# Second pass of the value projection moved behind the last outputs, and the next stage's first operands loaded one stage earlier

### What is the reference?

```python
def s5_mixer(u, ...):                      # state-space mixer, 32 groups of 16 channels
    ...
    y = jnp.einsum('ghp,bsgp->bsgh', cm, h).real + d_skip * uf
    y = jax.nn.gelu(y.reshape(B, S, D_SSM))
    y = y * jax.nn.sigmoid(y @ w_glu + b_glu)
    return y, h_last.real, h_last.imag

def mem_kv(mem, g_mem, w_k, w_v):          # keys and values of the memory tokens
    m = rmsnorm(mem, g_mem)
    return (m @ w_k).reshape(...), (m @ w_v).reshape(...)

def layer(...):
    z = rmsnorm(x, g_mix) @ w_in
    y_pool, new_hist = pool_mixer(z[..., :D_POOL], ...)
    y_ssm, hr, hi = s5_mixer(z[..., D_POOL:], ...)
    x = x + jnp.concatenate([y_pool, y_ssm], axis=-1) @ w_out
    ...                                    # cross attention over mk, mv, then the MLP
```

### Which lines change?

The outputs of groups 8 to 23 carry one slice at every odd group (16 to 23); slices 24 to 31, the second pass of the values, run behind the last outputs and the transposes of the tails. Those transposes use the PSUM of the injections instead of that of the memory pass. w_glu is loaded and split, and the first four y blocks are loaded, in the mixers' stage, into memory that holds over to the next; its SyncE program no longer waits for the last pass's stores (the next stage waits for them where it overwrites their buffer).

```diff
         def slice_with_output(g):
-            return 8 + g // 2 if g < 8 and g % 2 else 16 + (g - 8) // 3 * 2 + (g - 8) % 3 if g >= 8 and (g - 8) % 3 < 2 else None
+            return 8 + g // 2 if g < 8 and g % 2 else 16 + (g - 9) // 2 if 8 <= g < 24 and g % 2 else None
...
# SyncE, mixers
+                sp.wait_ge(inj_mm, PAIRS)
+                sp.dma_start(glu_raw, io["w_glu"][0].rearrange("(k p) n -> p k n", p=P)).then_inc(between.glu_in, 16)
                 store_outputs(2)
                 store_outputs(3)
                 sp.wait_ge(last_ok, 4)
...
-                sp.wait_ge(kv_st, 16 * sum(PASS_STORES))
+                sp.wait_ge(late_st, STEP // 2 * 16)
+                sp.wait_ge(stored, 7 * STEP // 2 * 16)
+                sp.wait_ge(pooled_ok, 8)
+                for i in range(4):
+                    sp.dma_start(between.v[:, i], scr["y"][:, :, 2 * i:2 * i + 2].rearrange("m p j c -> p m (j c)")).then_inc(between.gate_in[i], 16)
                 sp.wait_ge(kT_st, 4 * 16)
                 sp.wait_ge(pool_st, 9 * 16)
-                sp.wait_ge(late_st, STEP // 2 * 16)
-                sp.wait_ge(stored, (4 + 7 * STEP // 2 + 2) * 16)
+                sp.wait_ge(ends_st, 6 * 16)
...
# ScalarE, mixers
-                    if slice_with_output(g) in (23, 31):
-                        memory_pass(slice_with_output(g) // KD)
+                    if slice_with_output(g) == 23:
+                        memory_pass(2)
...
+                act.wait_ge(between.glu_in, 16)
+                act.wait_ge(pooled_ok, 8)
+                nc.scalar.activation(between.glu[:, 0], glu_raw, ACT.Copy).then_inc(between.glu_hi, 1)
+                memory_pass(3)
...
# VectorE, mixers
                 windows(7)
+                dve.wait_ge(between.glu_hi, 1)
+                nc.vector.tensor_tensor(between.glu[:, 1], glu_raw, between.glu[:, 0].bitcast(F32), ALU.subtract).then_inc(between.glu_lo, 1)
...
# TensorE, mixers
-                pe.wait_ge(kv_ok, 8)
+                pe.wait_ge(inj_ok, PAIRS)
                 for m in range(4):
-                    nc.tensor.transpose(kv_ps[0:STREAMS * HIST, 0, m * P:(m + 1) * P], own[:, m, STREAMS:P], ident[:])
+                    nc.tensor.transpose(inj_ps[0:STREAMS * HIST, 0, m * P:(m + 1) * P], own[:, m, STREAMS:P], ident[:])
...
                 ins.then_inc(last_tr, 1)
+                memory_slices(24, 32)
...
# next stage: SyncE
-                sp.dma_start(glu_raw, io["w_glu"][0].rearrange("(k p) n -> p k n", p=P)).then_inc(glu_in, 16)
-                load_block(0)
-                load_block(1)
                 sp.dma_start(bias[:], ...).then_inc(bias_in, 16)
                 for k in range(4):
                     sp.dma_start(raw[:, k], w[k]).then_inc(raw_in[k], 16)
                 load_pools(0)
-                load_block(2)
-                load_block(3)
+                sp.wait_ge(between.kv_st, 6 * 16)
                 for k in range(4, KD):
                     sp.dma_start(raw[:, k], w[k]).then_inc(raw_in[k], 16)
...
# next stage: ScalarE, VectorE, TensorE
-                act.wait_ge(glu_in, 16)
-                nc.scalar.activation(glu_hi, glu_raw, ACT.Copy).then_inc(gluhi_ok, 1)
                 block_half(0)
...
-                dve.wait_ge(gluhi_ok, 1)
-                for k in range(4):
-                    nc.vector.tensor_tensor(glu_lo[:, k], glu_raw[:, k], glu_hi[:, k].bitcast(F32), ALU.subtract).then_inc(glulo_ok, 1)
...
-                pe.wait_ge(glulo_ok, 4)
+                pe.wait_ge(glulo_ok, 1)
                 gate_products(0)
```

More of the change, by code:

```diff
@@ L710, in _, with __init__, hold_scale, hold_values @@
                                     tap_products(q // 2)
-def mixers_memory_and_pools(nc, outer, io, scr, phase, memT, steps):
+class Between:
+    COLUMNS = 12288
+    MORE = 4 * 4 * 2 * NC
+    def __init__(self, nc, lasting, base):
+        sem = lambda n: lasting.new("be_" + n)
+        at = lambda name, column, shape, dt: nc.alloc_sbuf_tensor_at("between_" + name, [P, *shape], dt, offset=base + 4 * column)
+        self.weights = at("weights", 0, [KD, D], F32)
+        self.glu, self.v = at("glu", 8192, [2, 4, DP], F32R), at("v", 12288 + KD, [4, 4, 2 * NC], F32)
+        self.glu_in, self.glu_hi, self.glu_lo, self.gate_in = sem("glu_in"), sem("glu_hi"), sem("glu_lo"), [sem(f"gate_in{i}") for i in range(4)]
+        self.kv_st = sem("kv_st")
+        self.h = at("h", 8192, [4, KD, P], F32)
+        self.rawkv = at("rawkv", 0, [2, 2, D], F32)
+        self.q_first = at("q_first", 0, [2, KD, P], F32)
+        k, q = at("k", 4096, [2, KD, MEM], F32R), at("q", 8192, [2, 2, KD, P], F32R)
+        self.k_hi, self.k_lo = (k[:, l] for l in range(2))
+        self.q_hi, self.q_lo = (q[:, l] for l in range(2))
+        self.g_in, self.w_q_in, self.h_in = sem("g_in"), [sem(f"w_q_in{k}") for k in range(KD)], [sem(f"h_in{i}") for i in range(4)]
+        self.k_in, self.v_in, self.khi, self.klo = (sem(n) for n in ("k_in", "v_in", "khi", "klo"))
+        self.q_in, self.qhi, self.qlo = [sem(f"q_in{i}") for i in range(2)], sem("qhi"), sem("qlo")
+        self.sk_in = [sem(f"sk_in{i}") for i in range(2)]
+    def hold_scale(self, g_query):
+        self.g_query = g_query
+    def hold_values(self, v_halves):
+        self.v_hi, self.v_lo = (v_halves[:, l] for l in range(2))
+def mixers_memory_and_pools(nc, outer, io, scr, phase, memT, steps, between):
     sem = lambda n: outer.new("s3_" + n)
@@ L728, in mixers_memory_and_pools @@
         HW = HC + STREAMS
+        kv = sb("kv", [P, 2, 512])
+        ext = sb("ext", [P, 2, EX, HW])
+        sums = sb("sums", [P, 2, EX - 1, HW])
+        toep = sb("toep", [P, 2, QG, 2 * P])
         ident = sb("ident", [P, P])
@@ L732, in mixers_memory_and_pools @@
         outm = sb("outm", [P, 2, 2, 2, STEP + 1, SG])
-        toep = sb("toep", [P, 2, QG, 2 * P])
         ha = sb("ha", [P, 2, PAIRS, NC])
@@ L744, in mixers_memory_and_pools @@
         wring = sb("wring", [P, WR, 512])
-        kv = sb("kv", [P, 2, 512])
         kT = sb("kT", [P, 2, MEM])
-        ext = sb("ext", [P, 2, EX, HW])
-        sums = sb("sums", [P, 2, EX - 1, HW])
         pooled = sb("pooled", [P, STEP, HW])
@@ L759, in mixers_memory_and_pools @@
         tail = sb("tail", [P, 4, HIST])
-        tails, tailp = hist, wring[0:HIST, 0]
+        tails, tailp = hist, sb("tailp", [HIST, DP])
+        glu_raw = injT[:].rearrange("p a b c n -> p (a b c n)").rearrange("p (k n) -> p k n", k=4)
         inj_ps = ps("inj", [P, 2, 512])
@@ L774, in mixers_memory_and_pools @@
         w_in, w_free = [sem(f"w_in{i}") for i in range(WR)], sem("w_free")
-        kv_ok, kT_tr, kT_ok, kv_st, kT_st = sem("kv"), sem("kT_tr"), sem("kT"), sem("kv_st"), sem("kT_st")
+        kv_ok, kT_tr, kT_ok, kv_st, kT_st = sem("kv"), sem("kT_tr"), sem("kT"), between.kv_st, sem("kT_st")
         ext_in = [sem(f"ext_in{i}") for i in range(2)]
@@ L779, in mixers_memory_and_pools @@
             sem(n) for n in ("hist_tr", "hist", "cnt", "pooled", "pool_mm", "pool", "pool_st"))
-        tail_tr, tail_ok, late_st = sem("tail_tr"), sem("tail"), sem("late_st")
+        tail_tr, tail_ok, late_st, ends_st = sem("tail_tr"), sem("tail"), sem("late_st"), sem("ends_st")
         LEFT = lambda s: HC if s % 2 == 0 else HW
@@ L886, in _ @@
                 for part, name in enumerate(("new_ssm_re", "new_ssm_im")):
-                    sp.dma_start(io[name + "_s"][0].rearrange("b (q t) s -> (b q) (t s)", t=2), last[:, part]).then_inc(stored, 16)
-                    sp.dma_start(io[name + "_p"][0, 0].rearrange("(q t) s -> q (t s)", t=2), lastp[:, part]).then_inc(stored, 16)
+                    sp.dma_start(io[name + "_s"][0].rearrange("b (q t) s -> (b q) (t s)", t=2), last[:, part]).then_inc(ends_st, 16)
+                    sp.dma_start(io[name + "_p"][0, 0].rearrange("(q t) s -> q (t s)", t=2), lastp[:, part]).then_inc(ends_st, 16)
                 sp.wait_ge(tail_ok, 2)
-                sp.dma_start(io["new_pool_s"][0].rearrange("b e c -> e b c"), tails[:]).then_inc(stored, 16)
-                sp.dma_start(io["new_pool_p"][0, 0], tailp[:]).then_inc(stored, 16)
-                sp.wait_ge(kv_st, 16 * sum(PASS_STORES))
+                sp.dma_start(io["new_pool_s"][0].rearrange("b e c -> e b c"), tails[:]).then_inc(ends_st, 16)
+                sp.dma_start(io["new_pool_p"][0, 0], tailp[:]).then_inc(ends_st, 16)
+                sp.wait_ge(late_st, STEP // 2 * 16)
[3 more added lines that the diff above has]
+                    sp.dma_start(between.v[:, i], scr["y"][:, :, 2 * i:2 * i + 2].rearrange("m p j c -> p m (j c)")).then_inc(between.gate_in[i], 16)
                 sp.wait_ge(kT_st, 4 * 16)
                 sp.wait_ge(pool_st, 9 * 16)
-                sp.wait_ge(late_st, STEP // 2 * 16)
-                sp.wait_ge(stored, (4 + 7 * STEP // 2 + 2) * 16)
+                sp.wait_ge(ends_st, 6 * 16)
             @block.gpsimd
@@ L996, in _ @@
                 act.wait_ge(tail_tr, 1)
```

(33 more changed lines are left out.)

### What does the profiler show before the change?

The page is one execution under the profiler, slowest core; times in us unless marked ns, Lnnn a source line. Parts: engine busy times, 40 slices in busy tenths (PEclk is TensorE's granted clock), DMA queues, the critical chain, the costliest instruction groups (busy, mean ns, idle before and its releaser), DMA issues. The chain is left out here.

```text
span 2847.8 us, 36169 instructions
## 1 busy us (share of the span) xinstructions
PE 2657.1 (93%) x14103; PEld 2332.6 (82%) x14103; DVE 1429.0 (50%) x2275; ACT 987.0 (35%) x1816; POOL 91.0 (3%) x197
## 2 busy tenths in 40 slices
PE   7998796999899899799589999999989999999998
PEld 6887564888789877688489999999978888888887
DVE  5873462433311455366466666667744444544444
ACT  4331222332322344344256555556631112221211
POOL 0003000000000000000000000000000000000001
PEclk9999998999999999899799999999999999999999
DMA  5444985344443543477853474374363333623332
GB/s 163 125 136 137 262 205 175 133 160 167 162 137 93 193 143 134 174 283 287 307 173 119 155 248 140 119 256 147 120 236 104 90 103 93 218 86 96 85 81 67
DMA packets 374628, 449.48 MB, mean 158 GB/s; under 512 B 83773, under 2 KB 315517, under 8 KB 371964
## 3 DMA queue, kind: packets, MB, share of 16 engines
q1 hardware_dynamic: 349708, 424.85, 46.9%
q0 software_dynamic: 4736, 13.11, 1.5%
q10 hardware_dynamic: 20016, 9.21, 1.1%
HBM read 295.16 MB, written 151.94 MB: 157 GB/s over the span
## 5 line engine op out<-in xcount | busy, mean ns | idle before, releaser
L81 PE MATMUL s_ps_acc<-s_ops,s_w_hi 128*128 128x384 f32 (+1 forms) x1344 | 441.0, 328 | 39.3 <-DMA s_ops<-scr_h 29.2
L82 PE MATMUL s_ps_acc<-s_ops,s_w_hi 128*128 128x384 f32 (+1 forms) x1344 | 440.3, 328 | 0.0
L83 PE MATMUL s_ps_acc<-s_ops,s_w_lo 128*128 128x384 f32 (+1 forms) x1344 | 440.2, 328 | 0.0
L81 PE MATMUL s_ps_acc<-s_w_hi,s_a_hi 128*128 128x512 f32 x1088 | 424.4, 390 | 12.9 <-DVE s_w_lo L2764 11.5
L82 PE MATMUL s_ps_acc<-s_w_lo,s_a_hi 128*128 128x512 f32 x1088 | 424.1, 390 | 0.0
L83 PE MATMUL s_ps_acc<-s_w_hi,s_a_lo 128*128 128x512 f32 x1088 | 424.0, 390 | 0.0
L2779 DVE TENSOR_TENSOR s_xs<-s_xs,s_ps_acc 128x1024 f32<-128x1024 f32 x136 | 165.8, 1220 | 388.5 <-PE s_ps_acc L83 388.4
L81 PEld LDWEIGHTS s_ps_acc<-s_ops,s_w_hi 128*128 128x128 f32 x1344 | 254.3, 189 | 40.9 <-DMA s_ops<-scr_h 29.9
L82 PEld LDWEIGHTS s_ps_acc<-s_ops,s_w_hi 128*128 128x128 f32 x1344 | 254.3, 189 | 0.0
L83 PEld LDWEIGHTS s_ps_acc<-s_ops,s_w_lo 128*128 128x128 f32 x1344 | 254.2, 189 | 0.0
L81 PEld LDWEIGHTS s_ps_acc<-s_w_hi,s_a_hi 128*128 128x128 f32 x1088 | 204.7, 188 | 55.9 <-issue 13.5
(11 more groups left out here) (351 smaller groups left out, 4482.4 us busy)
## 6 DMA issues: line engine op xcount, KB each, us to landing
s_raw<-in_w_up_dram SPq DMA_DIRECT2D x96, 512.0 KB, 5.0
s_a<-scr_a SPq DMA_DIRECT2D x64, 512.0 KB, 5.0
s_raw<-in_w_down_dram SPq DMA_DIRECT2D x64, 512.0 KB, 3.7
scr_h<-s_hs SPq DMA_DIRECT2D x17, 1792.0 KB, 8.0
scr_a<-s_c SPq DMA_DIRECT2D x32, 768.0 KB, 4.3
s_ops<-scr_h SPq DMA_DIRECT2D x28, 768.0 KB, 10.4
s_x<-in_x_prompt_dram SPq DMA_DIRECT2D x32, 512.0 KB, 5.0
scr_a<-s_c SPq DMA_DIRECT2D x16, 640.0 KB, 3.8
```

The costliest lines, as they stand in the source:

```text
L81: nc.tensor.matmul(out, w_hi, x_hi, start=first, stop=False, skip_group_check=onto)
L82: nc.tensor.matmul(out, w_hi, x_lo, start=False, stop=False, skip_group_check=onto)
L83: return nc.tensor.matmul(out, w_lo, x_hi, start=False, stop=last, skip_group_check=onto)
```

### How fast was the old version?

| what | before |
|---|---|
| time, median of 3 runs (range) | 2851.1 us (2848.25 to 2852.35) |
| time of the profiled execution | 2849.71 us |
| its span | 2847.8 us |
| TensorE matmul busy | 2657.1 us, 93% |
| VectorE busy | 1429.0 us, 50% |
| ScalarE busy | 987.0 us, 35% |
| mean granted TensorE clock | 0.969 |
| HBM traffic over the span | 157 GB/s |

### What was expected?

TensorE, 93% busy, was taken as the bound. Last output 12 to 13 us earlier, next stage 9, first gate 17, less 1.5 for w_out, made 15.5 us: 2835.5 us, range 2830 to 2843.

### Faster or slower?

The edit hardly moved the run time (+0.47%).

The kernel became slower: 2861.2 us (2859.96 to 2864.4, six executions) against 2848.38 us of before on the same chip, a ratio of 1.0047 with the interval 1.0035 to 1.006. That is some 13 us more, where 15.5 us less were predicted.

The account below looks back on a forecast made before the run.

Parts of the forecast that it names:

- TensorE was taken for the only engine that counts there: At the last outputs, TensorE runs without a break to 466.3 us, then idles 27.56 us; no other engine counts.
- VectorE able to follow at a loss of about 1 us: At the last outputs, VectorE's last window had waited 6.55 us for TensorE, so only about 1 us is lost.
- The last output was to end near 452.5 us: Moving 8 slices of at most 1.88 us into the gap ends the last output near 452.5 us instead of 465.
- The tail to the next stage was to run beside the slices: After the last output, copies, stores and w_glu's split overlap the slices; next stage opens near 473.5 us, 9 us earlier.
- The first gate was to come 17 us earlier: At the next stage's start, 11.5 us shrink to one block's split; first gate near 476.5 us instead of 493.88.
- 1.5 us off for w_out: Before the first gates' sigmoid, w_out is still loaded only with the stage and split there; 1.5 us deducted.
- The term of 8 us for the early operands: Between next stage's opening and first gate, early w_glu and y blocks were given a gain of 8 us.
- The way to a slower time that was named: Behind the outputs, four weight buffers starve slices by 20 us or more, last pass holds the barrier: about 2858 us.

### Why was the prediction wrong?

The main cause: the 1 MB of w_glu, loaded early, was issued just ahead of the y stores. A store of 512 KB of pooled rows that followed then took 11.1 us to land instead of 6.5, and the issue of a value store on ScalarE 5.24 us. ScalarE could not empty the window product's PSUM, TensorE paused 5.70 us, its clock fell to half, and the last outputs, now without slices between them, ran at half clock for 37 us. With nothing but that load put behind the y stores the traced execution has no pause, and the time falls by some 15 us, from 1.0047 to 0.9994 of before. With the load left in place but the wait taken away (a second buffer for the pooled rows, the value stores on another queue) it falls by 18.5 us, to 0.9982. And with the slices where they had been, the early loads alone cost some 11 us.

The steps of the prediction, one by one:

- TensorE was taken for the only engine that counts there, with VectorE able to follow at a loss of about 1 us. This step failed. VectorE did cost only 0.7 us once the pause was gone, but the third engine was not looked at. ScalarE has a single buffer for pooled rows and waits for each block's store. In the kernel before that wait was there too, 2.93 us at the same group, but TensorE was busy with a slice in it. The change took that filling away and lengthened the wait with a load of its own.
- The last output was to end near 452.5 us. It ended near 473.6. Without the pause the prediction's arithmetic was right: 454.8 us with the wait taken away, 452.9 us with w_glu's load put behind the y stores.
- The tail to the next stage was to run beside the slices, and the stage to open near 473.5 us instead of 482.4. It opened at 474.9 us with the wait taken away, at 475.5 with w_glu's load put behind the y stores, and at 472.7 with the slices moved and no early load at all. This part held: the moved slices are worth 7 to 10 us up to there.
- The first gate was to come 17 us earlier, and nearly all of that was to stay: 1.5 us off for w_out. The first gate indeed came at 477.5 us with the wait taken away, 1 us from the forecast. But the product with w_out, where TensorE has long work again, came only 7.1 us earlier, at 512.9 instead of 520.0. From the opening of that stage to that product there are 37.6 us before and 36 to 38 us in every variant, with and without early loads. ScalarE waits for the gate's bias and splits w_out's first blocks ahead of the first sigmoid, and both are loaded only with the stage. In the change it waited 6.0 us there, 5.1 of them also for the 2 KB of bias; TensorE then stood idle 6.9 us after two gate products and ran the next ones at half clock. The term of 8 us for the early operands was worth nothing: it ended in a wait for other operands.
- The way to a slower time that was named, weight buffers starving the slices behind the outputs, was not it: those waits came to 3.3 us at the most, and to nothing in the change.

So of the 15.5 us forecast, 7.1 us were there at the product with w_out once the wait was taken away, and 5.1 us in the whole time; the 8 us of the early operands never reached the path; and the pause with its half clock took away 18.5 us, which makes the kernel 13 us slower.

The contention fits what the Trainium skill says in "DMA: Bandwidth & Descriptors", section "Issuing engines are not separate DMA queues": DMAs started by different engines end up on the same 16 DMA engines and interleave there. The trace agrees: w_glu was issued by SyncE and the pooled block by ScalarE, and the second landed after 11.1 us with the first ahead of it and after 5.4 us without. By that rule alone, which the forecast did not apply, an early load is not free just because its own engine has nothing to do.

What remains open: the w_glu load is probably not the only way into the pause. With the slices moved and no early load at all, seven of ten executions were some 7 us under before and three some 8 us over it, and with w_glu's load put behind the y stores one of ten was 13 us over. These four had a granted clock of 0.963 to 0.965 over the whole execution, where the others had 0.968 to 0.972; with the wait taken away none of ten was like them (at most 2843.26 us). That the four paused long is therefore likely, the more so as the traced execution without early loads paused 0.83 us at the same place, but no trace shows it.

### What carries over to other kernels?

Before filling work is moved out of a stretch, look on every engine for waits that it hides, those for a store to land above all, and give such a buffer its double first. An operand fetched early has to go behind the stores that something waits for, and it pays only if the next stage's first long product does not wait for another operand, however small, that still comes late. Where a stretch consists of short matmuls, a pause in it can cost several times its length in clock; one long matmul group left inside it brought the clock back.

### What did the runs show of the hardware?

After the pause TensorE's clock stayed at half (1.2 GHz) for 37 us, although its records show it busy 5.00 of 5.00 us in these stretches; it rose within 2 us of the first slice behind the outputs (twelve short transposes stand between). With one slice directly after the same pause (5.71 us) it was full again within 7 us. The same outputs, without slices, held the full clock when no such pause came before them (1.00 from 436 to 455 us). So at one and the same stream of matmuls the clock stood at either level for tens of microseconds, according to what had gone before. Pauses of 5.0 to 6.2 us at this place ended in the half clock in all four kernels that had them; pauses of 0.7 and 0.8 us among the last outputs left it at 1.00.

The Trainium skill, "TensorE: Matmul & The Clock Gate", Part 1, calls the throttled state the default, which activity releases. The fall after the pause and the rise with the slices agree. The 37 us at half clock, in which the records show the engine busy throughout, do not follow from that sentence, and why they came no run shows.

With nothing changed but the place of w_glu's load, the issue of one and the same 512 KB value store held ScalarE for 1.81 us with the load behind the y stores and for 5.24 us with it ahead of them; in the kernel before, where the store comes at 409.23 us, it took 0.41 us. So an engine can be held by an issue alone, here by 3.4 us more with 1 MB more issued ahead of it. And the 2 KB of bias took 7.3 us to land in the change, hardly less than the 512 KB blocks of w_out issued right behind them (7.6 to 9.4 us): the size of a load said little about when it landed.
